# Preparation of the RWKV recurrence inside the attention units, merge products in pieces between the inversion steps

## The edit

The preparation's operations are dealt out over the attention units, one to five of them behind each unit on VectorE, with their ScalarE and TensorE parts at fixed units. In the arena their buffers take the place of arrays that are free by then. PSUM banks are fixed in this stretch: one for the turned scores, two for scores, two for values, one for the fillers, two for the preparation. Fillers now run behind all 20 units (six merge jobs). No merge jobs stand between the head sums any more; four run in pieces of 2 to 8 products of a pair between the steps of the recurrence. The turning of the attention outputs comes after the products of pairs. The products W and U become one of double width.

```diff
-MERGE_CUTS = {"attention": 5, "ksum": 4, "levels": 1, "state": 1, "Y": 1}
-LATE_SHIFTS = (6, 8, 10, 12)
-FILL_UNITS = [u for u in range(len(UNITS)) if u < len(UNITS) - 2]
+MERGE_CUTS = {"attention": 6, "levels": 4, "state": 1, "Y": 1}
+EARLY_SHIFTS = (0, 2, 12)
+LATE_SHIFTS = (4, 6, 8, 10)
+FILL_UNITS = list(range(len(UNITS)))
+UP_AT, KSUM_AT, BONUS_AT = (3, 5, 7), 11, 13
...
+        if u in UP_AT:
+            q = UP_AT.index(u)
+            jobs += [("up", w, q) for w in "wa"] if q < 2 else [("up", "g", q) for q in range(2)]
+        if u == KSUM_AT:
+            jobs += [("ksum", q) for q in range(2)]
+        if u == BONUS_AT:
+            jobs += [("bonus", q) for q in range(2)]
...
-        + [("oaT", t) for t in range(TT)] + [("omT", t) for t in range(TT)]
-        + [("up", w, q) for w in "wag" for q in range(2)]
-        + [("ksum", q) for q in range(2)] + merge_jobs("ksum") + [("bonus", q) for q in range(2)]
         + [("vtok", t) for t in range(TT)]
         + [("tok", "k", t) for t in range(TT)] + [("ta", hh) for hh in range(2)] + [("tok", "b", t) for t in range(TT)]
         + [(w, hh) for w in ("A1", "A") for hh in range(2)] + [("KR", hh, t) for hh in range(2) for t in range(TT)]
         + [("Rb", hh) for hh in range(2)]
-        + [(w, e) for w in ("M1", "KV") for e in range(2)]
-        + merge_jobs("levels") + inverse_jobs()
-        + [(w, c) for w in "WU" for c in range(2)] + [("rhat", e) for e in range(2)]
+        + [("oaT", t) for t in range(TT)] + [("omT", t) for t in range(TT)]
+        + [("M1", e) for e in range(2)] + merge_jobs("levels") + [("KV", e) for e in range(2)] + inverse_jobs()
+        + [("UW", c, t) for t in range(TT) for c in range(2)] + [("rhat", e) for e in range(2)]
...
+LATE_BANK |= {job: 5 for job in FILL}
+for _u in range(len(UNITS)):
+    LATE_BANK |= {("turn", _u): 0, ("scores", _u): 1 + _u % 2, ("values", _u): 3 + _u % 2}
+for _q in range(2):
+    LATE_BANK |= {("up", "w", _q): 6, ("up", "a", _q): 7, ("up", "g", _q): 6 + _q, ("ksum", _q): 6 + _q,
+                  ("bonus", _q): 6 + _q}
 LATE_BANK |= {job: n % 6 for n, job in enumerate(inverse_jobs())}
-LATE_BANK |= {job: 6 for job in merge_jobs("levels")}
+LATE_BANK |= {job: 6 + n % 2 for n, job in enumerate(merge_jobs("levels"))}
+LATE_BANK |= {("M1", 0): 0, ("M1", 1): 1, ("KV", 0): 2, ("KV", 1): 3, ("UW", 0, 0): 0, ("UW", 1, 0): 1, ("UW", 0, 1): 2,
+              ("UW", 1, 1): 3, ("rhat", 0): 4, ("rhat", 1): 5, ("Q", 0): 0, ("Q", 1): 1, ("PT", 1): 2, ("PT", 2): 3}
...
+            def prepared(u):
+
+                if u == 0:
+                    eng.wait_ge(s["R_zero"], 1)
+                    shift_mix(12)
+                if u == 1:
+                    shift_mix(0)
+                if u == 2:
+                    shift_mix(2)
+                    do(eng.memset(pat, 1.0))
+                    settle()
+                    do(eng.memset(pat.rearrange("p (a b) -> p a b", a=16)[:, :, 0:1], 0.0))
+                    do(eng.memset(dE[:, :, 0:1], 0.0))
+                if u == 3:
+                    shift_mix(4)
+                    eng.wait_ge(s["wa_done"], 2)
+                    do(ts(pp[:, 13, :], pp[:, 13, :], 0.5, 0.5, ALU.mult, ALU.add), s["xg_done"])
+                if u == 5:
+                    shift_mix(6)
+                if u == 6:
+                    do(tt(kkn, k_, bc(V("k_k"), 2, S), ALU.mult))
+                if u == 7:
+                    shift_mix(8)
+                    eng.wait_ge(s["decay_done"], 2)
+                    settle()
+                    flat = dE.rearrange("p a b -> p (a b)")
+                    do(eng.tensor_tensor_scan(flat, pat, flat, 0.0, ALU.mult, ALU.add), s["sums_done"])
+                if u == 8:
+                    taken(eng, ("up", "a", 1))
+                    do(ts(aa, aa, 0.5, 0.5, ALU.mult, ALU.add))
+                    settle()
+                    do(tt(rk, aa, bc(V("k_a"), 2, S), ALU.mult))
+                if u == 9:
+                    shift_mix(10)
+                    do(tt(norm, kkn, kkn, ALU.mult), s["k_sq"])
+                if u == 10:
+                    do(tt(rk, rk, bc(omka, 2, S), ALU.add))
+                    settle()
+                    do(tt(k_, k_, rk, ALU.mult))
+                    settle()
+                if u == 11:
+                    do(tt(rk, r_, k_, ALU.mult))
+                    settle()
+                    do(tt(rk, rk, bc(V("r_k"), 2, S), ALU.mult), s["rk_done"])
+                if u == 12:
+                    eng.wait_ge(s["D_ready"], 2)
+                    do(tt(til["k"], k_, Di, ALU.mult), s["tilde_done"])
+                    do(tt(chunks(til["r"]), chunks(r_), dnow, ALU.mult), s["tilde_done"])
+                if u == 13:
+                    do(cp(DC.rearrange("p j c -> p (j c)"), dE[:, :, CH]))
+                    taken(eng, ("ksum", 1))
+                    do(ts(norm, norm, 1e-12, None, ALU.max))
+                if u in (14, 15):
+                    q = u - 14
+                    do(eng.reciprocal(half_of(norm, q), half_of(norm, q)))
+                    settle()
+                    do(tt(half_of(kkn, q), half_of(kkn, q), half_of(norm, q), ALU.mult))
+                    settle()
+                if u == 16:
+                    do(tt(aa, aa, kkn, ALU.mult))
+                    settle()
+                    do(tt(til["b"], aa, Di, ALU.mult), s["tilde_done"])
+                if u == 17:
+                    do(stt(chunks(til["a"]), chunks(kkn), -1.0, dprev, ALU.mult, ALU.mult), s["tilde_done"])
+                if u in (17, 18):
+                    q = u - 17
+                    full(("bonus", q))
+                    free(tt(half_of(bon, q), B(("bonus", q)).rearrange("p (j s) -> p j s", j=2), half_of(v_, q),
+                            ALU.mult), ("bonus", q))
...
-                if u == 3:
-                    eng.wait_ge(s["R_zero"], 1)
-                if 3 <= u < 10:
-                    shift_mix(2 * (u - 3))
+                prepared(u)
             settle()
             do(ts(stat[:, 6:7], stat[:, 0:1], 1.0, None, ALU.mult), s["values_done"])
 
 
-            r_, k_, v_ = pp[:, 0:4, :], pp[:, 4:8, :], pp[:, 8:12, :]
-            taken(eng, ("omT", 1))
...
-            do(eng.reciprocal(norm, norm))
-            settle()
-            do(tt(kkn, kkn, norm, ALU.mult))
...
+            def prepared(u):
+
+                if u == 2:
+                    eng.wait_ge(s["pp_done"], 2)
+                    do(act_(pp[0:DH, 12, :], pp[0:DH, 12, :], ACT.Tanh), s["wa_done"])
+                    do(act_(pp[:, 13, :], pp[:, 13, :], ACT.Tanh, scale=0.5), s["wa_done"])
+                if u - 1 in UP_AT[:2]:
+                    q = UP_AT.index(u - 1)
+                    for w, dst, bias in (("w", tmp, hw0), ("a", aa, ha0)):
+                        full(("up", w, q))
+                        for c in range(2):
+                            ins_ = act_(dst[:, 2 * q + c, :], halves(("up", w, q))[:, c, :], ACT.Tanh,
+                                        bias=bias[:, 2 * q + c:2 * q + c + 1], scale=0.5)
+                            free(ins_, ("up", w, q)) if c else do(ins_)
+                    settle()
+                    o4 = dE.rearrange("p (j c) n -> p j c n", j=4)[:, 2 * q:2 * q + 2, :, 1:CH + 1]
+                    do(act_(o4, tmp[:, 2 * q:2 * q + 2, :].rearrange("p j (c n) -> p j c n", n=CH), ACT.Copy,
+                            scale=-EM05 / 2, bias=-EM05 / 2), s["decay_done"])
+                if u == UP_AT[2] + 1:
+                    for q in range(2):
+                        full(("up", "g", q))
+                        free(cp(gg[:, 2 * q:2 * q + 2, :], halves(("up", "g", q))), ("up", "g", q))
+                if u == 9:
+                    eng.wait_ge(s["sums_done"], 1)
+                    do(act_(Di.rearrange("p j (c n) -> p (j c) n", n=CH), sums[:, :, 1:CH + 1], ACT.Exp, scale=-1.0),
+                       s["D_ready"])
+                    settle()
+                    do(act_(Dc, sums, ACT.Exp), s["D_ready"])
+                if u == KSUM_AT + 1:
+                    for q in range(2):
+                        full(("ksum", q))
+                        free(act_(norm[:, 2 * q:2 * q + 2, :], halves(("ksum", q)), ACT.Sqrt), ("ksum", q))
...
+                if u - 1 in FILL_UNITS[1::2]:
+                    filler(u - 1)
                 if u + 2 < len(UNITS):
                     exps(u + 2)
-                if u - 1 in FILL_UNITS[1::2]:
-                    filler(u - 1)
+                prepared(u)
...
-                copied(U[:, c], ("U", c))
+                if n in (4, 16):
+                    merge(MERGES["levels"][(4, 16).index(n)])
...
+            def prepared(u):
+
+                if u in UP_AT[:2]:
+                    pe.wait_ge(s["wa_done"], 1)
+                    q = UP_AT.index(u)
+                    use(("up", "w", q))
+                    use(("up", "a", q))
+                    for c in range(2):
+                        ct = 2 * q + c
```

(164 more changed lines are left out.)

128 lines of the change are left out of this document (39 added, 89 removed).

## The computation

```python
p = p + (prev - p) * shift_mix
r, k, v, xw, xa, xg = _split(p, RWKV_SPLITS)
w = -softplus(-(w0 + tanh(xw) @ w_up)) - 0.5
a = sigmoid(a0 + xa @ a_up)
g = sigmoid(xg) @ g_up
kk = heads(k * k_k)
kk = kk / maximum(norm(kk, axis=-1), 1e-12)
k = k * (1.0 + (a - 1.0) * k_a)
decay = exp(-exp(heads(w)))
# per token: state = state * w_t + (state @ a_t) b_t^T + v_t k_t^T ; y_t = state @ r_t, a = -kk, b = kk * a
y, _ = group_norm(scan(step, ...))
y = (y + sum(r * k * r_k) * v) * g
gates = sigmoid(merge_logits + b_merge)     # merge_logits: 3 x 1024 of the columns of h @ w_in
mixed = sum(gates * branches, axis=branch)
x = x + mixed @ w_out
x = x + moe_ffn(rmsnorm(x))                 # 32 experts, 4 for each token
```

## Baseline

| | us |
|---|---|
| median of 3 runs | 1386.73 (1384.94 to 1389.0) |
| the profiled execution | 1388.21 |
| its span in the profile | 1386.2 |
| TensorE (PE) busy | 1292.5 (93%) |
| VectorE (DVE) busy | 402.3 (29%) |
| ScalarE (ACT) busy | 168.5 (12%) |
| mean granted TensorE clock | 0.977 |

### Its profile

One profiled execution on the slowest core, in us unless ns is written; L12 is line 12 of the kernel. 1 busy time (PEld: TensorE's weight loads), 2 busy tenths in 40 slices (PEclk: granted clock), 3 DMA queues, 4 the chain that ended last, 5 costly groups with the idle time before them and its releaser, 6 DMA issues.

```text
span 1386.2 us, 18965 instructions
## 1 busy us (share of the span) xinstructions
PE 1292.5 (93%) x7808; PEld 658.4 (47%) x7808; DVE 402.3 (29%) x970; ACT 168.5 (12%) x393; POOL 13.3 (1%) x13
## 2 busy tenths in 40 slices
PE   6999999898899999999889898899989999999897
PEld 3558888676785543434324233242433334434332
DVE  4322463642252322222212222112212122222222
ACT  0002233523110100000000000000000000000000
POOL 0100000000000000000000000000000000000000
PEclk9998999999899999999999999999999999999999
DMA  7443132020187799999999999999999999999996
GB/s 277 161 175 122 62 122 104 26 116 14 59 350 320 298 408 426 427 426 429 426 429 426 430 425 430 426 429 426 429 426 428 426 428 427 428 427 428 427 427 295
DMA packets 33641, 456.22 MB, mean 329 GB/s; under 512 B 4127, under 2 KB 4511, under 8 KB 6207
## 3 DMA queue, kind: packets, MB, share of 16 engines
q1 hardware_dynamic: 33598, 455.61, 78.8%
HBM read 454.54 MB, written 1.05 MB: 329 GB/s over the span
## 4 chain that ended last, share of the span: by engine, by line
PE 70%; DMA 26%; DVE 2%; issue 2%; ACT 0%; SPq 0%; POOL 0%; DVEq 0%; POOLq 0%
PE banks L1322 66%; DMA arena<-experts 26%; PE banks L1325 3%; DVE arena L1025 1%; DVE arena L892 0%; DMA arena<-x 0%; DVE arena L733 0%; DVE arena L822 0%; SPq L479 0%; ACT arena L1168 0%; DVE arena L610 0%; ACT arena L1179 0%; DVE arena L824 0%; ACT arena L1204 0%; ACT arena L1199 0%
## 5 line engine op out<-in xcount | busy, mean ns | idle before, releaser
L1322 PE MATMUL banks<-arena 128*64 128x512 f32 (+7 forms) x7272 | 1227.0, 442 | 76.0 <-DMA arena<-experts 44.1
L1322 PEld LDWEIGHTS banks<-arena 128*64 128x64 f32 (+3 forms) x7272 | 599.8, 158 | 639.2 <-issue 606.3
L1096 DVE COPY arena<-banks 128x512 f32<-128x512 f32 x32 | 22.1, 692 | 367.8 <-PE banks L1322 367.8
L1062 DVE TENSOR_TENSOR arena<-banks,arena 128x512 f32<-128x512 f32 x64 | 44.1, 689 | 209.8 <-PE banks L1325 209.8
L1325 PEld LDWEIGHTS banks<-arena 128*128 128x128 f32 (+3 forms) x536 | 60.3, 140 | 83.5 <-issue 80.2
L1325 PE MATMUL banks<-arena 128*128 128x128 f32 (+3 forms) x536 | 86.2, 286 | 13.4 <-DVE arena L623 9.9
L1299 ACT ACTIVATE arena<-arena 128x256 f32<-128x256 f32 x64 | 26.6, 416 | 572.4 <-DVE arena L1066 572.4
L1297 ACT COPY arena<-banks 128x512 f32<-128x512 f32 x64 | 37.5, 585 | 267.7 <-PE banks L1322 267.7
L1025 DVE TENSOR_TENSOR arena<-banks,arena 128x512 f32<-128x512 f32 x32 | 22.1, 692 | 97.3 <-PE banks L1322 97.3
L1070 DVE SCALAR_TENSOR_TENSOR arena<-arena 128x256 f32<-128x256 f32 x64 | 27.3, 426 | 17.9 <-ACT arena L1299 17.9
L1073 DVE SCALAR_TENSOR_TENSOR arena<-arena 128x256 f32<-128x256 f32 x64 | 27.3, 426 | 2.2
(11 more groups left out here) (167 smaller groups left out, 250.6 us busy)
## 6 DMA issues: line engine op xcount, KB each, us to landing
arena<-experts SPq DMA_DIRECT2D x192, 2048.0 KB, 24.8
arena<-weights SPq DMA_DIRECT2D x22, 2048.0 KB, 7.6
arena<-x SPq DMA_DIRECT2D x2, 512.0 KB, 3.9
arena<-mem SPq DMA_DIRECT2D x1, 1024.0 KB, 13.0
arena<-x SPq DMA_DIRECT2D x1, 1024.0 KB, 17.5
out<-arena SPq DMA_DIRECT2D x2, 512.0 KB, 2.9
arena<-const SPq DMA_DIRECT2D x1, 910.5 KB, 10.9
arena<-up SPq DMA_DIRECT2D x2, 256.0 KB, 16.9
```

The lines of the kernel that those rows point to most:

```text
L1062: eng.tensor_tensor(hb.rearrange("p (g c n) -> p g c n", g=2, c=4), psum[:, 6, :].rearrange("p (c g n) -> p g c n", g=2, c=4), bc(bias, 3, ...
L1096: eng.tensor_copy(osb, psum[:, 7, :]).then_inc(s["bank7_out"], 1)
L1322: return pe.matmul(o, lhsT, rhs, start=start, stop=stop, skip_group_check=True)
```

## Timing with the edit

The kernel now needs 1.0% less time.

The changed kernel takes 1371.09 us (median of 5 runs, 1370.81 to 1378.57) against 1386.13 us for the kernel before (5 runs, 1382.7 to 1389.0). The ratio is 0.9895, with a 95% interval of 0.9877 to 0.9914: 15 us, 1.1%, faster.

What follows compares the result with a forecast made beforehand. TensorE was taken as the bound, its idle time as the possible gain. From 1386.7 us, 15 us of filled idle time and 3 us of clock were subtracted and 2 us of stalls added: about 1371 us, range 1363 to 1380.

Steps and rivals of the forecast that it cites:

- idle time behind attention: Preparation and inversion: TensorE idles 20.1 us waiting for results, evictions and masks; about 15 us of it will be filled.
- lost clock: Three of these stretches: granted clock of 0.93, 0.93 and 0.80 costs some 8 us; 3 us come back where gaps close.
- stalls in attention: Attention units: added VectorE work, with a 6.6 us reciprocal in two halves, costs 2 us of stalls.
- the gain would reach the end whole: After the recurrence: the experts' stream starts earlier by what is won before it, so nothing is lost later.
- the short waits: Inversion levels: waits for masks and copies of half a microsecond at each level stay.
- a stop of 4.0 us: Inversion: TensorE idles 4.0 us in one place, waiting for the turn through evictions and masks.
- the 30 us expected: Attention: VectorE gets about 30 us of added work, where it is busy 12.4 of 20 us.
- scores that run two units ahead: Attention: the half reciprocals exceed a unit's spare time, but scores computed two units ahead limit stalls to 2 us.
- The way to the other side: Hand-overs stall TensorE about 1 us in each of 20 units, pieces delay the inversion: 1391 us; chance of slower 0.03.

## Looking back

### Why the prediction was right

The forecast was 1371 us. Of TensorE's 20 us of idle time behind attention 15 us would be filled, 3 us of lost clock would come back, 2 us would be lost to stalls in attention, and the gain would reach the end whole. The time is 1371.09 us. The sum held, but two of its terms were mis-sized, and part of one error cancels against the other. The sizes below are of one stretch, from the first product of the attention units to the issue of the output weights' loads behind the recurrence: 245.4 us long before, 230.5 us and 229.8 us in two profiles of the changed kernel. Lost clock is busy time times the missing share of the granted clock.

**The main cause.** Merge products now run where TensorE used to wait between the steps of the recurrence. With the preparation inside attention but the merge jobs in one block ahead of the recurrence, the kernel took 1380.35 us, against 1372.62 us with the pieces: 7.7 of the 14.6 us. In that trace TensorE idled 14.5 us in the recurrence, as before the change (14.7 us), and with the pieces 6.6 and 5.3 us in two profiles. The other 6.9 us come with what that variant keeps of the change, above all the preparation's move into attention (its stretch has 4.3 us less idle time and 3.0 us less lost clock than before). The move also makes the room for the pieces: put into the kernel before, with the preparation left behind attention, they gained only 3.7 us (1387.25 to 1383.59 us), because VectorE's 6.55 us reciprocal, no longer covered, then held TensorE up 6.8 us. The Trainium skill says in "Perfetto Trace Analysis", section "Matmuls", that independent groups of products should rotate through different PSUM banks so that one group's evacuation overlaps the next group's products; here the traces agree as far as they go: the pieces' products run in two banks of their own while copies empty the other six, and the recurrence idles 8 us less. No run changed the banks alone.

**Idle time behind attention, 15 of 20 us to be filled.** This term was too large. The preparation and the recurrence idled 18.4 us before; the recurrence, with the preparation gone from there, idles 6.6 us in the first profile of the changed kernel and 5.3 us in the second, so 11.8 and 13.2 us went. In the first profile the largest waits left are 2.3 us among the products of pairs and 1.8 us in the middle of the levels; the others are of 0.4 to 1.1 us, the short waits that the forecast had left in.

**Why the longest gap was there.** The forecast put a stop of 4.0 us down to the turn through evictions and masks. That step failed. The stop stands behind the last level, among the products W and U, 2.6 us after the last mask was done, and near the end of a 2 MB load of weights. The changed kernel still had one like it in the fourth level, of 1.8 us in one profile and 2.4 us in the other, and with the load held back by one level it vanished (0.08 us idle while the load landed), though the order of evictions and masks was as it had been. That the 4.0 us of the kernel before had the same cause was read from its trace and not tried.

**Lost clock, 3 us expected.** 3.4 us by the first profile, 1.9 us by the second: 11.4 us before, 8.0 and 9.5 us after. The right size, as far as two executions can tell.

**Stalls in attention, 2 us expected.** Some 0.6 us came. VectorE was busy 52.8 us in attention before and 81.6 us with the preparation in it, 28.8 us more, near the 30 us expected; TensorE's idle time there went from 2.3 to 2.9 us in both profiles, and the half reciprocals of 3.35 us in units of 5.8 us were followed by no wait of TensorE. The forecast's reason, scores that run two units ahead, fits this, but no run took them away. The way to the other side that the forecast named, about 1 us lost to hand-overs in each of the 20 units, is not seen in any trace. This error and the one in the idle time have opposite signs, and the rest is small: the forecast was 15 - 2 + 3 = 16 us, the stretch of the first profile gives 11.8 - 0.6 + 3.4 + 0.3 of work = 14.9 us, that of the second 13.2 - 0.6 + 1.9 + 1.1 = 15.6 us. That the median met the forecast to a tenth of a microsecond is luck.

**The gain reaches the end whole.** This held. The output weights' loads are issued 16.0 us earlier, 1 us of it by chance of the start, and the medians differ by 15.0 us. In the changed kernel's second profile the rest behind that issue took 1372.9 - 368.7 = 1004.2 us, before it took 1386.2 - 381.5 = 1004.7 us.

**The product of double width** (W and U in one) was left out of the sum, rightly: with W and U apart the kernel took 1372.11 us, against 1372.62 us.

### What to carry to other kernels

In this kernel work without dependences was worth most in pieces of a microsecond or two between the steps of a chain, on the engine that is the bound, with PSUM banks of its own; the same work in one block ahead of the chain hid nothing of the chain (14.5 us of idle time against 6.6 us here). Before moving it, look for what it covers where it stands: here a 6.55 us reciprocal, which had to go to a stretch where its engine had spare time first. And look at the DMA row beside each unnamed wait: a wait that ends with a large load may go away when the load is moved, as it did in one trace here.

### What the runs showed that was not expected

**TensorE stops near the end of some loads, with no engine named, and its clock falls.** In and right behind the levels the stops were 4.0 us (before), 1.8 and 2.4 us (the changed kernel, two profiles), and the granted clock was down to 0.50 by the end of the stop or within 2 us of it. With the load held back by one level neither the stop nor the fall was there, and the stretch was 225.4 us against 229.8 and 230.5 us; of that 1.3 to 2.7 us are idle time and 1.8 to 3.3 us lost clock. Another stop, among the products of pairs at the end of the load before, stayed (2.7 us, with the clock at full speed). The held load landed beside small products too and brought no stop, so what decides is open.

**The clock fell without any gap of TensorE, in one execution.** The profiled execution of the changed kernel ran 1378.57 us, 7.5 us over the median. Behind the issue of the output weights' loads it took 1376.5 - 365.5 = 1011.0 us, against 1004.2 us in the other profile and 1004.2 to 1005.7 us in the profiles of the other five kernels. In windows around the first expert:

```profile
472.00:475.00 3.00, 3.00 (x10) 1.03 (x7) 0.00 (x0) 0.59 (x1) 0.00 (x0) 1.00 1.00 426
475.00:482.00 7.00, 7.00 (x16) 1.84 (x16) 0.00 (x0) 0.00 (x0) 0.00 (x0) 0.55 1.02 433
482.00:486.00 4.00, 4.00 (x20) 1.43 (x18) 1.58 (x4) 0.42 (x1) 0.00 (x0) 0.94 0.63 188
```

TensorE had products all the time, but from 472.7 to 475.9 us they were those of the experts' bias, whose weights fill 32 rows only; then the clock went to 1.2 GHz (half) for 7 us. The stream of the experts' weights, which otherwise runs at 427 GB/s, fell to 188 GB/s in the next 4 us. From 110 to 130 us behind the issue of the output weights' loads the DMA engines moved 323 GB/s here and 392 GB/s in the second profile: 1.4 MB less, an estimated 3.2 us at 427 GB/s. That is about half of the 6.8 us. Another 1.5 us, by the same estimate, had been lost in the 110 us ahead (324 against 330 GB/s), and 2.0 us lie behind the issue of the last stores of the output (6.35 us to the end, against 4.35 us). The second profile has the same products at the same place and keeps 2.4 GHz there; what decides between the two is open. The Trainium skill, in "TensorE: Matmul & The Clock Gate", section "What's actually happening", has the clock gated by how busy TensorE has been, with 1.2 and 2.4 GHz as its two levels; the two levels agree with the granted clock of this trace, 1.00 from 472 to 475 us and 0.50 from 476 to 482 us, but here it fell in a stretch that the profile counts as fully busy.

**The start varies.** The first turning product of attention began at 133.8 to 138.9 us in five profiles of the changed kernel and of variants that are the same up to there; a difference of one or two microseconds between two spans says nothing until such a stretch is compared in its place.
